# A hybrid layer in float32: the second half of w_o and nine pieces of expert weights loaded in the third branch, and smaller TensorE products

### What does this kernel compute?

```python
def hybrid_layer(x, p_i, cos, sin, ...):
    h = rmsnorm(x, attn_norm)
    (a_q, a_k, a_v, b_q, b_k, b_v, b_lr, b_r, c_qkv, c_beta, c_a, c_g,
     gate_logits) = jnp.split(h @ w_in, IN_OFFSETS, axis=-1)
...
    y_a = sliding_window_sink_attention(a_q, a_k, a_v.reshape(B, S, SWA_KV_HEADS, SWA_HEAD_DIM), sinks)
    log_a = jax.nn.log_sigmoid((b_lr @ gla_wa2 + gla_ba).astype(jnp.float32)) / GLA_GATE_NORM
    o_b = gla_attention(...)
    y_b = gated_head_norm(o_b, gla_norm, b_r)
...
    o_c = gated_delta_rule(...)
    y_c = gated_head_norm(o_c, gdn_norm, c_g)
    gates = jax.nn.sigmoid(gate_logits.reshape(B, S, N_BRANCH, D))
    merged = (gates[:, :, 0] * (y_a @ w_br_a) + gates[:, :, 1] * (y_b @ w_br_b)
              + gates[:, :, 2] * (y_c @ w_br_c))
    x = x + merged @ w_o
    x = x + hierarchical_moe(rmsnorm(x, ffn_norm), w_coarse, b_coarse, w_fine, b_fine,
                             w_gate_e, w_up_e, w_down_e)
    x = x + jax.nn.sigmoid(rmsnorm(x, ple_norm) @ w_ple_gate) * (p_i @ w_ple)
    return x
```

### What does the change do?

- The second half of `w_o` goes into scratch that is dead once the third branch's values are formed, no longer into a slot of the ring. It is issued when yT of the third branch is ready, with nine pieces of expert weights behind it; two more follow when w_br_a is used, and the rest later. The eighteen pieces are the same.
- The sliding window's values are formed in transposed form, six products of 512 columns into 64 partitions each, instead of 24 of 128 columns; the divisors are spread and transposed (eight transposes), ScalarE copies them, and VectorE multiplies straight into yT. The value transposes of this branch and their copies go. `w_br_a` is loaded in two halves with its rows in the order of the new yT.
- The gate's bias becomes a row of the weights that meets a row of ones (two products fewer a layer). The sums over gates go from eight products to four, the decay sums from eight to four, and the products of attention and values of both linear branches from pairs of 64 rows to 128 rows (16 to 8 each). ScalarE clears half a PSUM bank ahead of one of them.

```diff
+        if j == J_WO1:
+            return work[:, 2 * CHUNK_N + PIECE:2 * CHUNK_N + 3 * PIECE].rearrange("p (k n) -> p k n", k=KT)
...
-        return 16 * (L * len(range(j % 3, NS, 3)) + j // 3 + 1)
+        split = L + (j >= J_WA) if j % 3 == J_WA % 3 else 0
+        own = sum(i != J_WO1 for i in range(j % 3, NS, 3))
+        return 16 * (L * own + j // 3 + 1 + split)
...
-                sp.dma_start(ba_b[:, :], src[RANK:RANK + 1, :]).then_inc(s_par.sem, 16)
+                sp.dma_start(wa2[0:1, :], src[RANK:RANK + 1, :]).then_inc(s_par.sem, 16)
...
+                if name == "w_br_a":
+
+                    rows_of = one(a[name], L).rearrange("l (v j d) n -> v d (l j) n", v=KV_A, d=HD_A)
+                    for kv in range(KV_A):
+                        sp.dma_start(slot_view(j)[HD_A * kv:HD_A * (kv + 1)], rows_of[kv]
+                                     ).then_inc(s_slot[j % 3].sem, 16)
+                    return
...
+            def load_expert_chunk(n, experts, tiles=range(TILES), sem=None, slot=None):
+
+                pieces = slot_pieces(n % RING if slot is None else slot)
+                for j in tiles:
+                    sp.dma_start(pieces[j], chunk_rows(n, experts[j], 0, PIECE)
+                                 ).then_inc((sem or s_ex[n % RING]).sem, 16)
...
+                if j == J_WO1:
+
+                    sp.wait_ge(s_yT.sem, s_yT.at(L, 3))
+                    sp.dma_start(slot_view(j), one(a["w_o"], L)[:, :, 512:1024].rearrange("l (k p) n -> p (l k) n", p=P)
+                                 ).then_inc(s_wo1.sem, 16)
+                    load_expert_chunk(0, first[0])
+                    load_expert_chunk(1, first[0], (2, 3))
+                    load_expert_chunk(2, first[0], (0,))
+                    load_expert_chunk(5, first[0], (0, 1), s_ex5)
+                    sp.wait_ge(s_static_used.sem, chunk_used(L, J_WA))
+                    load_expert_chunk(3, first[0], (2, 3))
+                    continue
...
             sp.wait_ge(s_mg.sem, s_mg.at(L, 12))
-            load_expert_chunk(0, first[0])
-            load_expert_chunk(1, first[0], (2, 3))
-            load_expert_chunk(2, first[0])
+            load_expert_chunk(2, first[0], (3,))
             sp.wait_ge(s_static_used.sem, chunk_used(L, J_WO0))
             load_expert_chunk(3, first[0], (0, 1))
             sp.wait_ge(s_static_used.sem, chunk_used(L, J_WO1))
-            load_expert_chunk(3, first[0], (2, 3))
+            load_expert_chunk(2, first[0], (1, 2))
 
             sp.wait_ge(s_rt.sem, s_rt.at(L, 1))
             for place, (j, c0, c1) in zip(early_places, early_from):
                 sp.dma_start(place, chunk_rows(1, first[0][j], c0, c1)).then_inc(s_ex0.sem, 16)
-            load_expert_chunk(5, first[0], (0, 1), s_ex5)
...
-            for t in range(T):
-                for i, m in enumerate((causal, after, table("chunk0"), table("chunk1"))):
-                    last = mm(ps[:, 6, 64 + 16 * t + 4 * i:68 + 16 * t + 4 * i], m, gdec[:, t, :], start=True, stop=True)
+            for i, m in enumerate((causal, after, table("chunk0"), table("chunk1"))):
+                last = mm(ps[:, 6, 64 + 8 * i:72 + 8 * i], m, gdec.rearrange("p t h -> p (t h)"), start=True, stop=True)
...
             for t in range(T):
-                mm(ps[:, 0, t * 256:(t + 1) * 256], lr_parts[:, t * P:(t + 1) * P], wa2[:, :],
-                   start=True, stop=False)
-                last = mm(ps[:, 0, t * 256:(t + 1) * 256], table("ones")[0:1, :], ba_b[:, :],
-                          start=False, stop=True)
+                last = mm(ps[:, 0, t * 256:(t + 1) * 256], lr_parts[:, t * P:(t + 1) * P], wa2[:, :],
+                          start=True, stop=True)
...
                 if r:
-                    for half in range(2):
-                        o = CHUNK * half
-                        for hh in range(H):
-                            last = mm(ps[o:o + CHUNK, 2 + t, hh * P:(hh + 1) * P], attG[:, t, hh, o:o + CHUNK],
-                                      vnew[:, t, hh * P:(hh + 1) * P],
-                                      start=(t == 0 and half == 0 and hh == 0), stop=(hh == H - 1), skip_group_check=True)
+                    for hh in range(H):
+                        last = mm(ps[:, 2 + t, hh * P:(hh + 1) * P], attG[:, t, hh, :], vnew[:, t, hh * P:(hh + 1) * P],
+                                  start=False, stop=(hh == H - 1), skip_group_check=True)
...
             for t in range(T):
                 for g in range(2):
-                    for n in range(2):
-                        o = 4 * g + 2 * t + n
-                        last = mm(ps[:, 4, o:o + 1], la[:, t, g * P:(g + 1) * P],
-                                  table("chunk0" if n == 0 else "chunk1")[:, 0:1], start=True, stop=True)
+                    o = 4 * g + 2 * t
+                    last = mm(ps[:, 4, o:o + 2], la[:, t, g * P:(g + 1) * P], table("halves"), start=True, stop=True)
...
             for t in range(T):
                 pe.wait_ge(s_ab.sem, s_ab.at(L, 2))
+                for hh in range(H):
+                    mm(ps[:, 4 + t, hh * P:(hh + 1) * P], attB[:, t, hh, :], bt[:, t, 512 + hh * P:512 + (hh + 1) * P],
+                       start=(hh == 0), stop=False, skip_group_check=True)
                 for half in range(2):
                     r, n = CHUNK * half, 2 * t + half
                     if n:
                         pe.wait_ge(s_Sb.sem, s_Sb.at(L, n))
-                    out = ps[r:r + CHUNK, 4 + t, :]
-                    for hh in range(H):
-                        last = mm(out[:, hh * P:(hh + 1) * P], attB[:, t, hh, r:r + CHUNK],
-                                  bt[:, t, 512 + hh * P:512 + (hh + 1) * P], start=(hh == 0), stop=(n == 0),
-                                  skip_group_check=True)
-                    if n:
                         for g in range(2):
-                            last = mm(out[:, g * 256:(g + 1) * 256], qeT[:, g, t * P + r:t * P + r + CHUNK],
-                                      Sb[:, n - 1, g, :], start=False, stop=(g == 1), skip_group_check=True)
+                            last = mm(ps[r:r + CHUNK, 4 + t, g * 256:(g + 1) * 256],
+                                      qeT[:, g, t * P + r:t * P + r + CHUNK], Sb[:, n - 1, g, :],
+                                      start=False, stop=(g == 1), skip_group_check=True)
...
             def weighted_values():
+
                 pe.wait_ge(s_pt.sem, s_pt.at(L, 6))
+                pe.wait_ge(s_rd.sem, L + 1)
                 for t in range(T):
-                    for hh in range(HEADS_A):
-                        out = ps[:, 4 + 2 * t + hh // 4, (hh % 4) * P:(hh % 4 + 1) * P]
-                        for kb in range(t + 1):
-                            last = mm(out, pT[:, 3 * hh + (kb + 1 if t else 0), :], aq[:, kb, 640:768],
+                    for j in range(4):
+                        last = tr(ps[:, 4 + t, j * P:(j + 1) * P],
+                                  rden_rows[:, t, j].rearrange("p v d -> p (v d)"), ident)
+                    last.then_inc(s_rd_p.sem, 1)
+                for t in range(T):
+                    for kb in range(t + 1):
+                        for kv in range(KV_A):
+                            at = 12 * kv + (kb + 1 if t else 0)
+                            last = mm(ps[HD_A * kv:HD_A * (kv + 1), 6 + t, :],
+                                      aq[:, kb, 640 + HD_A * kv:640 + HD_A * (kv + 1)], pT[:, at:at + 10:3, :],
                                       start=(kb == 0), stop=(kb == t))
                     last.then_inc(s_pv.sem, 1)
-            merge_gate(2, J_GA0, 1, {(1, 0): weighted_values, (1, 6): lambda: y_transposes(2)})
+            merge_gate(2, J_GA0, 1, {(1, 0): weighted_values})
             merge_first(2, J_GA0)
             merge_second(2, J_GA0)
...
             need(J_WO0)
-            need(J_WO1)
+            pe.wait_ge(s_wo1.sem, 16 * (L + 1))
...
+            act.drain()
+            fn(lr_parts[0:1, :], one[0:1, :].broadcast_to([1, SEQ]), ACT.Copy)
...
@@ -1630,6 +1657,10 @@
                 act.wait_ge(s_trc.sem, s_trc.at(L, 4))
                 fn(wT[:, :, t * P:(t + 1) * P], ps[:, 2 + t, :].rearrange("p (h n) -> p h n", h=H), ACT.Copy)
                 if t == 0:
+
+                    act.drain()
+                    fn(ps[0:CHUNK, 2, :].rearrange("p (h n) -> p h n", h=H),
+                       table("chunk1")[0:CHUNK, :].unsqueeze(1).broadcast_to([CHUNK, H, P]), ACT.Copy)
                     act.wait_ge(s_vn.sem, s_vn.at(L, 1))
                 fn(u[:, t, :], ps[:, 4 + t, :], ACT.Copy).then_inc(s_wu.sem, 1)
...
@@ -1695,7 +1726,9 @@
                 act.wait_ge(s_pt_p.sem, s_pt_p.at(L, i + 1))
                 fn(pT[:, 4 * i:4 * i + 4, :], ps[:, 4 + i % 4, :].rearrange("p (k n) -> p k n", k=4), ACT.Copy
                    ).then_inc(s_pt.sem, 1)
-            take_yT(2)
+            for t in range(T):
+                act.wait_ge(s_rd_p.sem, s_rd_p.at(L, t + 1))
```

(47 more changed lines are left out.)

### What does the profiler show before the change?

How to read it: one execution, slowest core, us unless ns; L and a number is a source line. 1 busy time by engine, 2 the same in 40 slices (tenths; PEclk the granted TensorE clock), 3 DMA queues, 4 the chain that set the end, 5 groups by cost and what they waited for, 6 DMA issues and landing times.

```text
span 1718.6 us, 18370 instructions
## 1 busy us (share of the span) xinstructions
PE 1372.2 (80%) x7664; PEld 816.3 (47%) x7664; DVE 402.2 (23%) x783; ACT 221.7 (13%) x420; POOL 20.4 (1%) x24
## 2 busy tenths in 40 slices
PE   7999999997656564669989999999976545646797
PEld 6756888853212221223376578887532122212333
DVE  3353604134000000001144526141430000000012
ACT  1122311120000000000212223111200000000002
POOL 0001000000000000000000010000000000000000
PEclk9999999999868877789989999999988687877899
DMA  7342043399999999999632421324999999999992
GB/s 262 124 147 99 3 149 144 127 414 398 428 429 427 427 428 428 429 426 421 253 139 105 148 98 50 147 98 180 393 422 427 427 428 427 429 428 429 425 420 111
DMA packets 75771, 502.36 MB, mean 292 GB/s; under 512 B 5634, under 2 KB 8196, under 8 KB 44724
## 3 DMA queue, kind: packets, MB, share of 16 engines
q1 hardware_dynamic: 75188, 498.78, 70.6%
q0 software_dynamic: 512, 2.56, 0.4%
HBM read 500.27 MB, written 1.05 MB: 292 GB/s over the span
## 4 chain that ended last, share of the span: by engine, by line
PE 58%; DMA 34%; SPq 2%; DVE 2%; issue 1%; ACT 1%; DVEq 1%; ACTq 0%
DMA work<-in_w_down_e 12%; DMA work<-in_w_gate_e 12%; DMA work<-in_w_up_e 10%; PE ps L1124 10%; PE ps L790 9%; PE ps L1343 6%; PE ps L811 5%; PE ps L1143 5%; PE ps L1227 3%; PE ps L1354 3%; PE ps L1487 2%; SPq L662 1%; PE ps L1309 1%; PE ps L1282 1%; PE ps L1300 1%
## 5 line engine op out<-in xcount | busy, mean ns | idle before, releaser
L1343 PE MATMUL ps<-work 128*32 128x512 f32 x1152 | 219.7, 736 | 253.2 <-DMA work<-in_w_gate_e 68.2
L1343 PEld LDWEIGHTS ps<-work 128*32 128x32 f32 x1152 | 58.8, 132 | 412.6 <-issue 412.6
L1510 ACT ACTIVATE work<-ps 128x512 f32<-128x512 f32 (+3 forms) x200 | 104.8, 551 | 1111.1 <-PE ps L1330 412.7
L1124 PE MATMUL ps<-hT,ring 128*128 128x256 f32 x768 | 170.1, 380 | 0.0
L790 PE MATMUL ps<-ring,hT 128*128 128x512 f32 (+2 forms) x448 | 162.7, 518 | 0.7 <-ACT work L1510 0.7
L1124 PEld LDWEIGHTS ps<-hT,ring 128*128 128x128 f32 x768 | 144.9, 190 | 20.5 <-issue 1.4
L1855 DVE SCALAR_TENSOR_TENSOR work<-work,ps 128x512 f32<-128x512 f32 (+1 forms) x44 | 32.4, 736 | 502.9 <-ACT work L1510 502.9
L1354 PE MATMUL ps<-work 128*32 128x512 f32 x576 | 96.2, 654 | 32.2 <-DMA ring<-in_w_down_e 16.2
L790 PEld LDWEIGHTS ps<-ring,hT 128*128 128x128 f32 x448 | 79.2, 190 | 74.1 <-issue 72.1
L1343 PE MATMUL ps<-ring,work 128*32 128x512 f32 x384 | 109.9, 737 | 0.0
L811 PE MATMUL ps<-hT,ring 128*128 128x256 f32 x384 | 87.3, 390 | 1.6 <-DVE hT L1848 1.6
(11 more groups left out here) (297 smaller groups left out, 1231.7 us busy)
## 6 DMA issues: line engine op xcount, KB each, us to landing
work<-in_w_gate_e SPq DMA_DIRECT2D x36, 2048.0 KB
work<-in_w_up_e SPq DMA_DIRECT2D x36, 2048.0 KB
work<-in_w_down_e SPq DMA_DIRECT2D x36, 2048.0 KB
ring<-in_w_in SPq DMA_DIRECT2D x26, 2048.0 KB, 7.7
work<-in_w_down_e SPq DMA_DIRECT2D x24, 1024.0 KB, 12.1
ring<-in_w_gate_e SPq DMA_DIRECT2D x12, 2048.0 KB
ring<-in_w_down_e SPq DMA_DIRECT2D x12, 2048.0 KB
ring<-in_w_up_e SPq DMA_DIRECT2D x12, 2048.0 KB
```

Source lines behind the costliest of these rows:

```text
L1124: last = mm(ps[:, i, b * SEQ:(b + 1) * SEQ], w[:, k, c0:c0 + P], hT[:, k, :], start=(k == 0), stop=(k == KT - 1))
L1343: last = mm(ps[CAP * j:CAP * (j + 1), 6 + n % 6 // 2, :], xgT[:, k, CAP * j:CAP * (j + 1)], whole_block(n % RING, j, k), start=(k == 0), s ...
L1510: return nc.scalar.activation(*args, **kw)
```

### What were the times without the change?

| | |
|---|---|
| time, median of 3 runs (lowest to highest) | 1718.44 us (1717.58 to 1719.6) |
| the profiled execution: time; span | 1720.45 us; 1718.6 us |
| PE busy, share of the span | 1372.2 us, 80% |
| PEld, DVE, ACT, POOL busy | 816.3, 402.2, 221.7, 20.4 us |
| DMA, mean over the span | 292 GB/s, 502.36 MB |
| chain that ended last | PE 58%, DMA 34%, SPq 2%, DVE 2% |

### What happened to the run time?

Change in run time: -1.1%.

| | before | changed |
|---|---|---|
| time, median (lowest to highest) | 1719.02 us (1717.58 to 1720.15, 4 runs) | 1702.5 us (1700.45 to 1702.87, 4 runs) |
| profiled execution: span | 1718.6 us | 1701.1 us |
| PE busy; instructions | 1372.2 us; 7664 | 1354.7 us; 7488 |
| chain that ended last | PE 58%, DMA 34% | PE 58%, DMA 34% |

The ratio of the times is 0.9894, with a 95% interval from 0.9882 to 0.9905: 16.5 us less, where 16.4 had been forecast.

What follows compares the result with a forecast made beforehand. TensorE's path to the first used expert chunk was taken to set when the DMA-bound expert loads start. Its terms gave 9 - 0.8 = 8.2 us per layer, so 1718.4 - 16.4 = 1702 us, 8 in 10 within 1696 to 1709.

Steps and rivals of the forecast that it cites:

- The early pieces are worth little: Expert loads: nine of eighteen early pieces start some 30 us sooner, worth little alone, only keeping them from becoming the limit.
- The gain passes the experts undiminished: After TensorE's path, expert loads run at 420 GB/s without a break; 8.2 us saved per layer, 16.4 in two layers.
- sums over gates, 1.68 to 0.79: Linear branches: four fewer sums over the decay gates save an estimated 0.3 us per layer.
- bias products, 2.31 to 0.87: Gate's bias: its separate products go, 2 x 0.62, saving 1.25 us per layer.
- decay sums, 1.68 to 0.79: Linear branches: the eight decay-sum products of 1.68 us are halved, saving 0.85 us per layer.
- attention by values in both linear branches: Product of attention and new values, 1.51 us, nearly halved: 0.6 twice, same in the second branch, 1.8 us per layer.
- sliding window's values, 5.36 to 0.87 + 2.73: 24 value products of 5.36 us become eight transposes, 0.97, and six wide products, estimated 2.6: 1.8 us less per layer.
- its transposes and their copies: Third branch: the transposes and the wait for their copies, from 308.91 to 311.13, vanish, saving 2.2 us per layer.
- wait for the second half of w_o: Ahead of the products with w_o: the wait of 0.85 us vanishes in each layer.
- clearing copy, waits laid bare: 0.8 us taken off each layer's gain for a zero-filling copy on ScalarE and waits that less filler exposes.
- The wide products run in pairs: Sliding window's values: six wide products run in pairs side by side, estimated 2.6 us; 5.2 us if they don't overlap.
- The way to a slower time: No overlap of wide products; eleven early megabytes delay w_o's first half, router, w_ple some 11 us a layer: about 1729 us.

### Why was the prediction right?

The prediction was that the early loads matter little, that TensorE's path up to the first used expert chunk sets when the long stretch of loads starts, and that this path gets 8.2 us shorter in each of the two layers. The measured gain is 16.5 us, and its main cause is that path: with the sliding window's values alone put back the kernel took 1710.11 us instead of 1702.5, with the small products of the linear branches alone put back 1712.12, and with the new loads alone 1717.53 against 1720.03 of the kernel before. In the traces the stretch from the end of a layer's first projections to the gather of the tokens behind the router got 8.26 and 8.49 us shorter in the two layers; over both layers 8.0 of that are the small products, 6.3 the values, and 2.4 the loads, mostly the wait for `w_o`.

1. *The early pieces are worth little.* Right, and more so than the prediction said. With the nine pieces issued late again and all else new, the time stayed at 1702.4 us. The prediction added that they keep the loads from becoming the limit. That step failed: the start of the late loads moves forward with the path (the third merge ends sooner as well), so the last of the eighteen pieces cost TensorE a wait of 1.92 us, but behind the point where the first used chunk had released the next load. From there on the DMA engines, at 427 GB/s, bound the layer, and they had loads to do: from the gather to the second layer's first transposes it took 482.29 us with the pieces late and 482.25 without.

2. *The gain passes the experts undiminished.* Right. In the first layer the gather behind the router starts at 374.91 us instead of 382.30, 7.4 sooner; the second layer's first transposes start at 857.16 instead of 864.32, 7.2 sooner. (The stretch that the change touches got 8.26 shorter, but the changed kernel's trace had come to it 0.87 later, through slower first projections, 30.34 us against 29.65, and a later start.) The load that the first used chunk releases is issued 9.0 us after the gather in both kernels. The chain of waits itself takes another way there, through VectorE's routing work to a load issued at 416.20 us; but the DMA share stays between 0.93 and 1.03 in every window from 386 to 430 us, so the stretch of loads starts with the earlier one. Its rate is 426 to 429 GB/s in both kernels. The Trainium skill ("DMA: Bandwidth & Descriptors", section "Bandwidth") gives 425 GB/s for a 16 MB load issued from GpSimd by one core; the 427 of this trace, with loads issued from SyncE, agrees.

3. *The sum.* It came out, by terms that were off both ways. That it came out so closely is luck: terms too high by 2.1 us met terms too low by 2.1 (first layer, from the two chains):

| term, us | forecast | measured |
|---|---|---|
| sums over gates, 1.68 to 0.79 | 0.3 | 0.89 |
| bias products, 2.31 to 0.87 | 1.25 | 1.44 |
| decay sums, 1.68 to 0.79 | 0.85 | 0.89 |
| attention by values in both linear branches | 1.8 | 0.55 |
| sliding window's values, 5.36 to 0.87 + 2.73 | 1.8 | 1.76 |
| its transposes and their copies | 2.2 | 1.40 |
| wait for the second half of w_o | 0.85 | 0.85 |
| clearing copy, waits laid bare | -0.8 | 0 |
| rows shortened beside them (1.98 to 1.78; 20.84 to 20.60) | none | 0.44 |
| sum | 8.2 | 8.2 |

   - *Attention by values* was the largest miss. The step was that half as many products take a little over half the time. The old halves of 64 rows wrote to different halves of the partitions, and they had largely run side by side already: in the second branch the 16 half products and the state products between them took 4.04 us in the chain of waits (194.01 to 198.05), and the 8 full ones with the same state products 4.01 (190.90 to 194.91). In the timeline of the kernel before, products of the two halves start in turn some 0.05 us apart, where eight instructions of 128 rows and 128 columns in a row took 0.87, 0.11 each.
   - *The transposes*: from the end of the value products to the branch products it was 4.82 us and is 3.65, and the first branch products took 7.14 and take 6.91. The forecast took 2.2 from the start of the transposes, but the last four of the gate product's 16 instructions had run inside the wait for the copies; now all 16 stand on the path, 3.65 us where twelve took 2.59.
   - *The sums over gates* were put at 0.3, a third of what they saved. Their 16 instructions of 4 columns took 1.68 us, about 0.105 each; halving the count halves the time, although the columns stay the same.
   - *The clearing copy* cost nothing. From the start of the products before it to the sums after it TensorE took 4.90 us in either kernel (169.02 to 173.92, and 167.36 to 172.26); ScalarE had the time, but no more: its copies end at 172.21 us, and the chain runs through them there.

4. *The wide products run in pairs.* Right: six products are twelve instructions of 512 columns. In the products with w_o 48 of these take 20.60 us, 0.43 each, so one after another twelve would take 5.15; they took 2.73. The Trainium skill ("TensorEngine Tiling (Array Packing)", section "Overview", under "Theoretical Speedup") has products with at most 64 stationary columns packed two at a time, up to twice as fast; the trace agrees with 1.9 times.

5. *The way to a slower time* (w_o's first half, the router and the last small weights held up behind eleven megabytes) did not happen: there is no wait ahead of the products with w_o in the changed kernel's chain, nor ahead of the router.

What the medians leave unclear, the traces settle: singly the three parts measured 19.7 us against 16.5 for the whole, but in the stretch that they touch they save 8.27 and 8.51 us in the two layers, and the whole 8.26 and 8.49. The two profiled executions differ by 17.5 us; the first projections, the same in both kernels, were 0.7 slower in the changed one in the first layer (30.34 against 29.65 us) and 1.8 faster in the second (27.89 against 29.65). What stays open is why they ran slowly for longer in one execution than in another.

### What carries over to other kernels?

Where a stretch that the DMA engines bound started from a full buffer, filling the buffer sooner gained nothing (1702.4 us with nine loads late, 1702.5 with them early). Look at whether the DMA share falls to nothing ahead of the first use; where it does, shorten the path to that use, for here that came back one for one (some 8.4 us a layer, 16.5 in all). When a product is made smaller, read first whether the pieces ran side by side and what ran inside the wait that vanishes. For products of at most 128 columns count instructions, not columns.

### What did the runs show of the hardware?

A float32 product with one to eight columns cost about as much as one with 128: 16 instructions with 4 columns took 1.68 us, 16 with one column 1.68, 8 with two columns 0.79, 8 with eight columns 0.79, and 16 with 128 columns 1.79 to 1.89. The Trainium skill ("TensorEngine Tiling (Array Packing)", section "Performance Considerations") has a product with one column as long as one with 60; here the flat part reached to 128.

The clock at the start of the second layer differed between executions of the same instructions. After TensorE had been idle for some 5 us, the granted clock stood at 0.50 (1.2 GHz) up to about 872 us in the kernel before, 3.6 us into the first projections; in the changed kernel it was at 0.93 in the window before 862 us and at 1.00 (2.4 GHz) from there on, 0.6 us into them. The first projections took 29.65 and 27.89 us, a difference of 1.8 us that no line of the change explains. In the first layer it was the other way round (29.65 and 30.34 us), and there the granted clock does not tell why: it stands at 1.00 from 16 to 22 us in both kernels, while 6, 8 and 11 of these instructions ran per 2 us in the kernel before and 6, 6 and 9 in the changed one. Two windows of the kernel before (length, busy us of PE, PEld, DVE, ACT and POOL, granted clock, DMA share, GB/s):

```profile
870.00:872.00 2.00, 2.00 (x6) 1.55 (x6) 0.00 (x0) 0.00 (x0) 0.00 (x0) 0.50 0.00 0
872.00:874.00 2.00, 2.00 (x10) 1.73 (x9) 0.00 (x0) 0.00 (x0) 0.00 (x0) 0.91 0.00 0
```

And two of the changed kernel, whose first projections begin at 861.42 us, those of the other at 868.78:

```profile
860.00:862.00 2.00, 1.22 (x7) 0.93 (x7) 1.34 (x2) 0.00 (x0) 0.00 (x0) 0.93 0.72 294
862.00:864.00 2.00, 2.00 (x11) 1.77 (x10) 0.00 (x0) 0.00 (x0) 0.00 (x0) 1.00 0.00 0
```

The column before the DMA share is the granted clock: 0.50 and 0.91 in the one, 0.93 and 1.00 in the other, at the start of the same work.
